# A two-layer decoder step: key transposes over three banks, value units begun by SyncE, experts in sets of two and three

**Profile.** The page is one execution under the profiler, slowest core; times in us unless marked ns, Lnnn a source line. Parts: engine busy times, 40 slices in busy tenths (PEclk is TensorE's granted clock), DMA queues, the critical chain, the costliest instruction groups (busy, mean ns, idle before and its releaser), DMA issues.

```text
span 2230.8 us, 23850 instructions
## 1 busy us (share of the span) xinstructions
PE 1960.8 (88%) x9394; PEld 895.3 (40%) x9394; DVE 681.1 (31%) x1058; ACT 305.3 (14%) x661; POOL 135.2 (6%) x248
## 2 busy tenths in 40 slices
PE   8988777999989988778899999999998899979783
PEld 5555323777446454234233342233342233423231
DVE  0144533343031354424412123121223212131114
ACT  0055212000000255130000010000000000000000
POOL 0002520000000003500000000000000000000000
PEclk9999878999999999668799998999998899989997
DMA  9376967799985567855389895587495589999992
GB/s 321 109 257 216 274 195 273 294 367 383 353 312 174 202 216 235 268 189 187 114 327 346 329 393 189 193 314 290 183 377 219 218 330 386 361 336 356 395 393 79
DMA packets 227251, 610.83 MB, mean 274 GB/s; under 512 B 13506, under 2 KB 16578, under 8 KB 224066
## 3 DMA queue, kind: packets, MB, share of 16 engines
q1 hardware_dynamic: 207298, 483.17, 59.6%
q0 software_dynamic: 19840, 126.11, 16.4%
HBM read 603.33 MB, written 72.74 MB: 303 GB/s over the span
## 4 chain that ended last, share of the span: by engine, by line
PE 79%; DVE 8%; ACT 4%; DMA 4%; issue 3%; SPq 2%; DVEq 0%; ACTq 0%
PE psum L1111 25%; PE psum L1122 12%; PE psum L1025 8%; PE psum L803 5%; PE psum L838 5%; DMA ring<-in_we_up 4%; PE psum L1042 3%; PE psum L840 3%; PE psum L1002 3%; PE psum L1129 2%; PE psum L903 2%; SPq L690 2%; PE psum L959 2%; ACT ring L1206 2%; PE psum L1089 2%
## 5 line engine op out<-in xcount | busy, mean ns | idle before, releaser
L1111 PE MATMUL psum<-ring,kv_or_h 128*64 128x512 f32 (+1 forms) x3072 | 602.9, 552 | 24.1 <-DMA ring<-in_we_up 12.4
L1111 PEld LDWEIGHTS psum<-ring,kv_or_h 128*64 128x64 f32 x3072 | 225.2, 140 | 395.7 <-issue 367.2
L1122 PE MATMUL psum<-ring,kv_or_h 128*64 128x512 f32 x1344 | 308.9, 615 | 15.5 <-ACT kv_or_h L1369 12.1
L1730 DVE TENSOR_SCALAR q_or_o<-q_or_o 128x512 f32<-128x512 f32 (+1 forms) x48 | 18.9, 394 | 604.6 <-ACT q_or_o L1362 604.6
L1122 PEld LDWEIGHTS psum<-ring,kv_or_h 128*64 128x64 f32 x1344 | 96.9, 142 | 205.4 <-issue 183.8
L803 PE MATMUL psum<-ident,ring 128*128 128x128 f32 (+1 forms) x952 | 143.9, 292 | 35.1 <-ACT ring L1206 27.2
L1025 PE MATMUL psum<-xT,ring 128*128 128x288 f32 x704 | 173.1, 410 | 0.4 <-ACT xT L1217 0.4
L803 PEld LDWEIGHTS psum<-ident,ring 128*128 128x128 f32 (+1 forms) x952 | 106.0, 146 | 111.2 <-issue 43.1
L1025 PEld LDWEIGHTS psum<-xT,ring 128*128 128x128 f32 x704 | 135.1, 192 | 38.1 <-ACT xT L1217 0.5
L1206 ACT COPY ring<-psum 128x512 f32<-128x512 f32 (+1 forms) x240 | 127.8, 572 | 119.0 <-PE psum L803 118.2
L1731 DVE RECIPROCAL q_or_o<-q_or_o 128x512 f32<-128x512 f32 (+1 forms) x48 | 141.7, 2953 | 1.7
(11 more groups left out here) (223 smaller groups left out, 1349.1 us busy)
## 6 DMA issues: line engine op xcount, KB each, us to landing
ring<-in_we_gate SPq DMA_DIRECT2D x56, 2048.0 KB, 12.8
ring<-in_we_up SPq DMA_DIRECT2D x56, 2048.0 KB, 15.8
ring<-in_we_down SPq DMA_DIRECT2D x56, 2048.0 KB, 15.9
ring<-in_cache_sb_k SPq DMA_DIRECT2D x128, 256.0 KB, 3.5
ring<-in_cache_sb_v POOLq DMA_DIRECT2D x128, 256.0 KB, 3.7
out<-in_cache_swa_k POOLq DMA_DIRECT2D x16, 2040.0 KB, 11.4
out<-in_cache_swa_v POOLq DMA_DIRECT2D x16, 2040.0 KB, 11.4
ring<-in_w_in SPq DMA_DIRECT2D x12, 2048.0 KB, 20.3
```

Of the source, the lines that this page charges most:

```text
L1111: last = pe.matmul(b[BT * h:BT * h + BT, 0:width], x[:, k % FPC, k // FPC, :], moving, start=k == 0, stop=k == KD - 1)
L1122: last = pe.matmul(b[BT * h:BT * h + BT, :], hT_of[:, j, half, :], f[:, h * CH:(h + 1) * CH], start=first and half == 0 and j == 0, stop=f ...
```

**Timings so far.**

| what | value |
|---|---|
| time, median of 3 runs | 2231.55 us (2222.41 to 2233.89) |
| the profiled execution | 2232.54 us, span 2230.8 us |
| busy: PE, DVE, ACT, POOL | 88%, 31%, 14%, 6% |
| granted TensorE clock, mean | 0.921 of full speed |
| DMA | 610.83 MB, mean 274 GB/s |
| attention of layer 0 and of layer 1 | about 113 to 342 us and 765 to 996 us |
| experts | about 1069 to 2193 us |

**Task.**

```python
for layer in range(2):                      # 256 prompt tokens and 8 x 4 sample tokens
    qa, ka, va, qb, kb, vb = split(x @ w_in[layer])
    oa = dilated window softmax attention   # samples: 1024 cached rows per sequence
    ob = stick-breaking attention           # samples: 8 pages of 128 cached rows, found by a page table
    x = layer_norm(alpha * x + concat(rms(oa), rms(ob)) @ w_o)
    if layer == 0:
        x = layer_norm(alpha * x + swiglu(x, w_gate, w_up, w_down))
    else:                                   # top 2 of 8 experts, each 1024 -> 3584 -> 1024
        x = layer_norm(alpha * x + sum(gate[e] * swiglu(x, we_gate[e], we_up[e], we_down[e])))
```

**Change tried.** Three things change. In attention, the transposes of the keys go round three PSUM banks (0, 1, 7) in place of two; a head's sum over its values is a step of its own, put after the next unit, and no longer follows the turning of its weights at once; the value units are loaded by SyncE after the key units, with the page numbers of the first group read once, and no longer by GpSimd. In the expert phase the four pairs become three sets, (0,7), (1,6,3) and (2,5,4), in which each step of the heavy expert is followed by as many light steps as the set has light experts, all of the first one's before the second's. The scatter of a finished block is cut into three pieces, of which one is put behind each following G, U or D.

```diff
-PAIRS = ((0, 7), (1, 6), (2, 5), (3, 4))
+SETS = ((0, 7), (1, 6, 3), (2, 5, 4))
...
             steps.append(("key", g, n) if phase < 2 else ("value", g, n))
+            if turned is not None:
+                steps.append(("sum", turned))
+                turned = None
             for kind in ("probs", "score"):
-                steps += [(kind, h) for h, at in enumerate(HEAD_PLACES[kind]) if at == (phase, n)]
+                heads = [h for h, at in enumerate(HEAD_PLACES[kind]) if at == (phase, n)]
+                steps += [(kind, h) for h in heads]
+                if kind == "probs" and heads:
+                    turned = heads[0]
...
+        TP_BANK[_u] = (0, 1, 7)[(4 * _k + _x) % 3] if _step[0] == "key" else None
...
-MOE_STEPS = [(pair, pos, p) for pair in PAIRS for p in range(STAGES) for pos in pair]
+def interleaved(heavy, *lights):
+
+    rest = [(pos, p) for pos in lights for p in range(STAGES)]
+    n = len(lights)
+    return [x for p in range(STAGES) for x in [(heavy, p)] + rest[n * p:n * p + n]]
+
+
+MOE_STEPS = [(some, *x) for some in SETS for x in interleaved(*some)]
...
+def scattered(steps):
+
+    out, ready, fresh = [], [], []
+    for step in steps:
+        out.append(step)
+        if step[0] in ("G", "U", "D"):
+            out += ready[:1]
+            ready = ready[1:] + fresh
+            fresh = []
+        if step[0] == "D" and MOE_STEPS[step[1]][2] == STAGES - 1:
+            fresh = [("scatter", step[2], t) for t in range(T)]
+    return out + ready + fresh
...
+                for n in range(2 * NU, UNITS):
+                    g, k = divmod(n - 2 * NU, NU)
+                    m, c = VALUE_UNITS[k]
+                    dst, loaded = att[L]["units"][n % POSITIONS], value_unit_in[n % POSITIONS]
...
+                        load_pages(sp, L, dst, "cache_sb_v", loaded, numbers)
...
-                        load_pages(pool, L, dst, "cache_sb_v", loaded, numbers)
...
-                if u >= 2:
-                    pe.wait_ge(tp_free, u - 1)
-                for o, src in zip(dst(bank(u % 2)), parts):
+                if tp_before[u] is not None:
+                    pe.wait_ge(tp_free, tp_before[u] + 1)
+                for o, src in zip(dst(tp(u)), parts):
...
+
+                def head_sum(n):
+                    m, h = HEAD_ORDER[n]
+                    pe.wait_ge(tp_free, units + UNIT_AT["probs", n] + 1)
+                    bank6_free(before("score", ("sum", n)), n)
```

More of the change, by code:

```diff
@@ L51 @@
 CAP = (2, 3, 2, 1, 1, 1, 1, 1)
-PAIRS = ((0, 7), (1, 6), (2, 5), (3, 4))
-BLOCK_LIST = [(pos, k) for pair in PAIRS for pos in pair for k in range(CAP[pos])]
+SETS = ((0, 7), (1, 6, 3), (2, 5, 4))
+BLOCK_LIST = [(pos, k) for some in SETS for pos in some for k in range(CAP[pos])]
 BLOCKS = len(BLOCK_LIST)
@@ L190, in attention_order @@
 def attention_order():
-    steps = []
+    steps, turned = [], None
     for phase in range(4):
@@ L208, in attention_order @@
             steps.append(("select", g))
-    return steps
+    return steps + [("sum", turned)]
 ORDER = attention_order()
@@ L226 @@
     ATT_UNITS += 2 + _step[2] if _step[0] == "turn" else UNITS_OF.get(_step[0], 0)
+TP_BANK = {}
+for _step in ORDER:
+    for _x in range(2 + _step[2] if _step[0] == "turn" else UNITS_OF.get(_step[0], 0)):
+        _u = UNIT_AT[_step] + _x
+        _k = sum(y[0] == "key" for y in ORDER[:ORDER.index(_step)])
+        TP_BANK[_u] = (0, 1, 7)[(4 * _k + _x) % 3] if _step[0] == "key" else None
+for _u in range(ATT_UNITS):
+    if TP_BANK[_u] is None:
+        TP_BANK[_u] = next(b for b in (0, 1) if b != TP_BANK.get(_u - 1))
 SCORES = GROUPS * (NU + 1)
@@ L255, in expert_order @@
     after_first, mid, end = ([[] for _ in range(n + 2)] for _ in range(3))
-    early = blocks_of(PAIRS[0][0])
+    early = blocks_of(SETS[0][0])
     steps = [("pick", early[0]), ("gather", early[0]), ("turn", early[0])]
@@ L259, in expert_order @@
         after_first[0] += [("pick", b), ("gather", b), ("turn", b)]
-    for b in blocks_of(PAIRS[0][1]):
+    for b in blocks_of(SETS[0][1]):
         after_first[0] += [("pick", b)]
@@ L263, in expert_order @@
         end[0] += [("turn", b)]
-    per = 2 * STAGES
-    for i, (heavy, light) in enumerate(PAIRS):
+    for i, some in enumerate(SETS):
+        first = MOE_STEPS.index((some, some[0], 0))
+        places = [(first + 5, b) for pos in some[2:] for b in blocks_of(pos)]
         if i:
[L267 to L275, removed]
+            before = MOE_STEPS.index((SETS[i - 1], SETS[i - 1][0], 0))
+            places += [(before + 2 + k, b) for k, b in enumerate(blocks_of(some[0]) + blocks_of(some[1]))]
+        for at, b in places:
+            after_first[at] += [("pick", b)]
+            mid[at] += [("gather", b)]
+            end[at] += [("turn", b)]
     for at, (_, pos, p) in enumerate(MOE_STEPS):
@@ L291, in expert_order @@
         steps += end[at]
-    return steps + mid[n] + end[n]
+    return scattered(steps)
 MOE_ORDER = expert_order()
@@ L318 @@
         PB_FREED[_u + _x] = ("added", ADD_AT[_step] + _x + 1) if _step[0] == "scatter" else ("act", PB_ACT[_step] + _x + 1)
-Y_BANK = {b: 3 if pos == pair[1] else k for pair in PAIRS for pos in pair for k, b in enumerate(blocks_of(pos))}
+Y_BANK = {b: 3 if pos in some[1:] else k for some in SETS for pos in some for k, b in enumerate(blocks_of(pos))}
+FINISHED = [x[2] for x in MOE_ORDER if x[0] == "D" and MOE_STEPS[x[1]][2] == STAGES - 1]
+Y_AT = {b: n for n, b in enumerate(FINISHED)}
+PICKED = [x[1] for x in MOE_ORDER if x[0] == "pick"]
+PICK_AT = {b: n for n, b in enumerate(PICKED)}
 WHICH = {b: k for b, (_, k) in enumerate(BLOCK_LIST)}
@@ L489, in hybrid_decode_step, with tp @@
                 u += n
+        tp_bank = []
+        for u0, name in sorted((u0, name) for (_, name), u0 in tp_at.items()):
+            if name == "att":
+                tp_bank += [TP_BANK[x] for x in range(ATT_UNITS)]
+            else:
+                tp_bank += [(0, 1, 7)[x % 3] if name == "k" else x % 2 for x in range(6)]
+        tp_before = [next((y for y in reversed(range(x)) if tp_bank[y] == tp_bank[x]), None) for x in range(len(tp_bank))]
         loads = [0] * NSLOT
+        def tp(u):
+            return bank(tp_bank[u])
         def slot_view(s, k=KD):
@@ L637, in _ @@
                 sp.wait_ge(tables_in, 16 * 11)
+                held = page_numbers(sp, range(PAGES * GSEQ))
                 for n in range(2 * NU):
@@ L644, in _ @@
                         first = PAGES * (GSEQ * g + what[1]) + PAGES // 2 * what[2]
-                        numbers = page_numbers(sp, range(first, first + PAGES // 2))
+                        numbers = page_numbers(sp, range(first, first + PAGES // 2)) if g else held[first:first + PAGES // 2]
                     position_free(sp, L, n)
@@ L652, in _ @@
                         load_pages(sp, L, dst, "cache_sb_k", loaded, numbers)
-                sp.wait_ge(d_scored, SCORES * (L + 1))
-                load(names[L, "wo", 0])
+                for n in range(2 * NU, UNITS):
+                    g, k = divmod(n - 2 * NU, NU)
+                    m, c = VALUE_UNITS[k]
+                    dst, loaded = att[L]["units"][n % POSITIONS], value_unit_in[n % POSITIONS]
+                    numbers = []
+                    if m:
+                        numbers = page_numbers(sp, [PAGES * (GSEQ + s) + c for s in range(GSEQ)]) if g else held[c::PAGES]
+                    position_free(sp, L, n)
+                    if m:
+                        load_pages(sp, L, dst, "cache_sb_v", loaded, numbers)
+                    elif c < SWA_TILES - 1:
+                        sp.dma_start(dst, window_rows(L, "cache_swa_v", g, "near")[:, c]).then_inc(loaded, 16)
+                    else:
+                        load_far(sp, L, dst, "cache_swa_v", g, loaded)
+                    if n == 3 * NU:
+                        sp.wait_ge(d_scored, SCORES * (L + 1))
+                        load(names[L, "wo", 0])
                 last = max(n for n in range(UNITS) if n % POSITIONS < 2)
@@ L659, in _ @@
                 sp.wait_ge(d_o, OUTS * (L + 1))
+                sp.wait_ge(pv_done, 2 * HEADS * (L + 1))
                 sp.wait_ge(tp_full, tp_at[L, "merge"])
@@ L721, in _ @@
             sp.wait_ge(plan_ready, 1)
-            for pair in PAIRS:
-                e = {pos: planned(1 + pos) if pos else 0 for pos in pair}
+            for some in SETS:
+                e = {pos: planned(1 + pos) if pos else 0 for pos in some}
                 for n in range(first, len(LOADS)):
-                    if MOE_STEPS[LOADS[n][0]][0] == pair:
+                    if MOE_STEPS[LOADS[n][0]][0] == some:
                         expert_load(n, e[MOE_STEPS[LOADS[n][0]][1]])
@@ L766, in _ @@
                             .then_inc(stored_kv, 16)
[L767 to L773, removed]
-                        load_pages(pool, L, dst, "cache_sb_v", loaded, numbers)
[L775 to L783, removed]
+                for w, out in enumerate((swk_s, swv_s)):
```

(40 more changed lines are left out.)

**Outcome.** The edit saved 6.4% of the run time.

The kernel after takes 2085.81 us (median of 4, 2082.86 to 2089.79) against 2228.81 us (2222.41 to 2233.89): a ratio of 0.9361, 95% interval 0.933 to 0.9392, 143 us less. The profiled execution took 2085.5 us, span 2083.7 us, mean granted clock 0.950.

A forecast was written before the change was run, and what follows sets the result against it. TensorE was taken to bound attention and experts, except under the last expert pair, which DMA sets. 2231.5 - 32 (attention) - 49 (experts: 33 sets, 16 scatter) = 2150 us, range 2110 to 2195.

The forecast's parts named there:

- the balance of the sets: Expert phase: (1,6,3) 434 us and (2,5,4) 370, together 804 against 837.4 for three pairs, so 33 us less.
- the scatter's term: Expert phase: scattering between the steps removes part of TensorE's 39.1 us wait for VectorE's additions, say 16 us.
- The stalls in the sets: Set (2,5,4): two light steps in a row and seven slots add 23 us to 347, giving 370.
- 87 us per block of tokens: Experts: rate from pair (1,6), four blocks in 347.0 us, giving 434 us for five blocks, 347 for four.
- The strongest way to slower: Experts: ring holds little over one step, every light step costs 31.9 us; without attention gain 2270 us; slower chance 0.03.
- two listed waits: Attention: 27.2 us for transpose-bank copies and 22.5 us for copies before sums; some 45 us removed, 32 us counted.
- the value loads: Attention: their change of queue is worth nothing, since no wait of TensorE names them.
- the 13 us deducted for it: Attention: faster units reach VectorE's unchanged scores-to-weights chain sooner, so of some 45 us only 32 are counted.

**Why the kernel is faster than was predicted.**

**The main cause of the outcome.** The change mostly takes short waits of TensorE for ScalarE and VectorE, round trips over shared PSUM banks, off the path, and each one removed is worth more than its listed wait. Of the 147.1 us by which the traced span fell, the attention phases account for 62.6; the experts account for 81.5, of which the scatter in spread pieces makes 53 to 54 and the sets 27 to 28.

**The step that failed.** The forecast of 81 us less, 32 in attention and 49 in the experts, was added up from listed waits, marked down, and from the balance of the sets. It had no term for what a wait costs beyond its listing. TensorE's idle time fell about as forecast; what the sum put at nothing is the time by which the same products were shorter busy:

| us less | forecast | measured in the traces | of it idle time of TensorE | of it busy time of the same products |
|---|---|---|---|---|
| attention, both layers | 32 | 62.6 | 36.6 | 26.0 |
| experts | 49 | 81.5 | 44.4 | 37.1 |
| whole span, 3 us of it between the two | 81 | 147.1 | 80.6 | 66.5 |

The mean granted clock rose from 0.921 to 0.950 with it. Not all of the 66.5 us is the clock: at one level of it, sixteen transposes in one go were busy 2.04 us, and cut in two by a wait of 0.29 us 1.09 + 1.15. How the rest divides was not measured. That the idle time came so near to the forecast is in part luck, since within the experts two errors cancel: with four pairs the spread pieces took 28 us of idle time away, where 16 were forecast for them, and the sets another 16, where 33 were.

**The experts: the sets were sized nearly right, the scatter wrong.** The prediction said that sets of two and three would balance TensorE's work with the transfers and save 33 us, and that spreading the scatter would save about 16 of the 39.1 us in which TensorE waited for VectorE's additions. Undone one at a time, the parts of the expert phase add up:

| expert phase, us | blocks scattered whole | pieces spread |
|---|---|---|
| four pairs | 1161.8 | 1107.6 |
| three sets | 1133.5 | 1080.3 |

The sets save 28 and 27 us, the spread pieces 54 and 53. So the scatter's term failed twice: it was put at 16 of 39.1 us without a reason given, and even the whole wait would have been too little. With the sets kept and blocks scattered whole, at places like the old ones, the kernel took 2132.7 us, 47 more, and its trace tells where 51 of the phase's 53 us lie: 38 us of listed wait at the scatter (42.8 against 4.9, for any engine), less 5 at the transposes that wait in its place, and 18 us by which the same products were longer busy. The 18 go with the clock: the stretches of both sets of three stood at a granted 0.97 with whole blocks and at 1.00 with pieces, and right behind one run, in which TensorE was busy 7.85 of 11.90 us, the clock read 0.58 for 4 us. The Trainium skill says in "TensorE: Matmul & The Clock Gate", in the section "What's actually happening", that the lower clock is the array's default and that activity releases it; the trace agrees, with 0.86 during the run, 0.58 after it and 1.00 later. Transfers hid next to nothing of the waits, except under a last pair of two light experts, which took 251 us to the end of the kernel with whole blocks and with pieces.

**The stalls in the sets were sized about right, on a rate that was too high.** The prediction took 87 us per block of tokens from a pair with four blocks, which held scatter waits, and added 23 us for light steps in a row on a ring of seven slots, 804 us for the two sets of three experts; they took 427.8 + 345.6 = 773.4. With four pairs and spread pieces that pair took 331.3 us, 83 per block; by that rate five and four blocks are 414 and 331 us, and the sets lie 14 us above it each, the last one 11 above the 335 us that the prediction gave to its transfers. So what the sets add to their blocks was 28 us where 23 were given, all to the last one, and the rate carried the scatter's cost. The strongest way to slower, in which the ring can't run ahead and no light step hides its 31.9 us of transfers, would have made the set with five blocks 480 us (484 by the prediction's own 87 us per block); it took 427.8.

**The attention phases: 63 us and not 32.** The prediction took two listed waits, 27.2 us for a transpose bank and 22.5 us for the copy before a sum, let 45 of them go, deducted 13 because VectorE's chain would be reached sooner, and gave the value loads nothing. The parts, each by what putting it back alone costs:

- The third bank came out near its listed wait: with the keys in two banks again the kernel took 2109.9 us, 24 more, and the attention phases 21. That is in part luck, since of the 27.2 us listed only 11.4 went away, to 15.8. In a key unit without a head ScalarE's 0.59 us copy is gone from the chain, and the period falls from 3.46 to 2.97 us, where a wait of 0.29 us was listed.
- The late sum was sized too small. With the sum put back right behind the turning the kernel took 2132.0 us, 46 more (32 in the profiled execution's attention phases). It takes away not one wait but two: in nearly every head the next head's scores no longer wait for VectorE to copy the sum out of the shared bank either. That second wait was 20.1 us in 20 places before and 10.7 in 2 after, and the prediction left it out.
- The value loads were priced at nothing since no wait of TensorE named them before. With GpSimd loading them again the kernel took 2098.3 us, 12 more, and TensorE waited 9.7 us for the last window values. The queue was not on the path before; the faster units bring it there: GpSimd needed 4.56 us per unit of four loads and their page numbers, and had the last of these units issued 9 us later in its phase than SyncE. The Trainium skill says in "DMA: Bandwidth & Descriptors", in the section "SWDGE vs HWDGE vs iDMA", that GpSimd writes its transfers' descriptors by software, while SyncE's and ScalarE's have hardware for it that is faster to set up; the traces agree as far as the same load instruction took 0.54 us on GpSimd and 0.34 on SyncE (medians), and they show no reason for it.

In the attention phases the three put-backs cost 21 + 32 + 11 = 65 us, near the 62.6 gained, but that they add up is not shown: the traced execution of the kernel after has the slowest attention, 415.1 us, of four with the same attention code; the other three, traced with only the experts changed, took 409.5 to 412.3, with the same idle time within 2 us. Against those the put-backs cost up to 82, and in the measured times they come to 24 + 46 + 12 = 82. So with the other two parts in place each may be worth more than alone, and nothing shows that VectorE's chain took back the 13 us deducted for it. The times with the sum put back spread from 2121.7 to 2136.2 us, and the traced execution was the fastest of them; why was not settled.

**What to carry to other kernels.**

When two banks take turns between TensorE and an engine that empties them, put one piece of such work behind each larger step rather than the pieces in a run: here a run paid a round trip per piece, 2.75 us where a piece alone took 1.06, and a lower granted clock behind it. Count the round trips that a reordering removes, all of them, also those behind a shared bank, and price each by the period with and without it rather than by the listed wait (here 0.49 us and 0.29). When a forecast is a sum of waits, ask also what the same instructions will be shorter busy without them: here it was 66.5 us beside 80.6 of idle time. A queue without a listed wait still has a rate (here 4.56 us per unit); compare it with the period that the faster consumer will have, and ask when the last unit has to be there.

**What the runs showed of the hardware.**

The cost of a scatter run goes on after its last wait: in the 4 us behind one run TensorE was busy all the time at a granted clock of 0.58, and over the long stretches a granted 0.97 against 1.00 went with 18 us of longer busy time. And the place of a run in another engine's order matters beside the run: with seven of the twelve blocks' runs behind a gate's products, where VectorE has a reciprocal of 3.37 us to do first, whole blocks cost 84 us over the kernel, at places like the old ones, most of them behind up and down products, 47. A wait that cuts a row of sixteen transposes in two cost 0.49 us, of which 0.29 were listed as a wait and 0.20 as busy time.
